# A two-block transformer kernel on one core: slot numbers spread inside the expert loop, two more places for weights, three expert units ahead of the gates, and the next block's first unit ahead of the last four

## The chip, the cores and the metric

The kernel runs on one core of one Trainium2 chip. The metric is device time in microseconds (us), the median of three runs. Matrix products run on TensorE (PE; its weight loads are PEld), elementwise work on VectorE (DVE), ScalarE (ACT) and GpSimd (POOL), and SyncE (SP) issues the loads from memory, which 16 DMA engines carry out.

## The reference

256 tokens of width 1024 pass through two layers of a first block (three kinds of attention, then a mixture of experts) and two layers of a second block (gated linear attention, gMLP and block attention, then a feed-forward part). The change lies in the experts of the first block. All of it is float32.

```python
def grouped_moe(h, router_w, router_b, w_gate, w_up, w_down):
    scores = jax.nn.sigmoid((h @ router_w).astype(jnp.float32))
    ...                       # the best of 4 groups, and in it the best 2 of its 4 experts: gate
    for e in range(N_EXPERTS):                                # 16
        hid = jax.nn.silu(h @ w_gate[e]) * (h @ w_up[e])      # 1024 -> 512
        out = out + gate[..., e:e + 1] * (hid @ w_down[e])    # 512 -> 1024
...
        ffn = grouped_moe(h, router_w, router_b, w_gate[i], w_up[i], w_down[i])
        ple = jax.nn.sigmoid(h @ ple_gate[i]) * (p[i] @ ple_proj[i])
        h = layer_norm(DEEPNORM_ALPHA * h + ffn + ple, ln2_g[i], ln2_b[i])
```

## The kernel before, in words

**Weights come in units of 1 MB.** `weight_plan` lists all units in the order in which they are loaded. A dense unit is split by ACT into a rounded high part and by DVE into the rest (`split_scalar`, `split_vector`, lines 427 to 439), and PE multiplies with three products. An expert unit is used as it is. An expert has six: `gate e 0`, `up e 0`, `gate e 1`, `up e 1` (two halves of the inner dimension for the first two matrices) and `down e 0`, `down e 1`. `add_experts` puts the down units of expert e behind the gate and up units of expert e + 1, which is the order in which PE takes them.

**Places.** A unit lands in one of 13 places: three raw ones, the three high and three low parts that the splits otherwise fill (`weights_at_hi`, `weights_at_lo`), the parameters' place (AT_PARAMS) and three stretches of the arena, AT_A, AT_PLE and AT_GAINED, where the first block's working data lie at other times. `assign_places` (line 348) chooses while the program is built: for each unit of the plan the allowed place with the smallest `free_from`, the first of them on a tie. An expert unit leaves its own plan number there; a dense unit leaves its number less 2.2 at its raw place and its number at the two places of its split. At a layer's first expert unit the four special places are given numbers that stand for when they become free. For a layer's last units some places are left out, so that the next block's loads find theirs free.

**The load queue.** `sync_program` walks through the plan on SP. `load_unit` (line 417) waits until the former unit of the place has been used up (PE's semaphore for an expert unit, DVE's split for a dense one in a raw place) or, for the first use of a special place, until the data there are done with; then it issues the load. `before_unit` issues parameters ahead of certain units. SP does this strictly in the plan's order. In the middle of it stands, once for each layer, a wait for the flag of the second pass, which is run only if an expert has over 64 tokens.

**Feed.** `Feed` (line 394) has ACT and DVE split dense units ahead of their use, three at most; `behind_experts(1)` has them split the next block's first unit, in the last round of the expert loop.

**The expert stage on PE** (`tensor_experts`, line 1469). It projects the four `ple gate` units, between them the router and the counts that number each expert's tokens (`slot`). Then it turns the slot numbers (`slot T`), spreads each expert's row over all partitions (`spread`, 16 matmuls; ACT and DVE copy them to `slot_b` in the arena), picks the tokens of a group of four experts into 64 slots each (`pick`, which needs the 0/1 columns that POOL makes by comparison in `hot_columns`) and enters the loop. Round e holds: first half of gate and up of expert e; transposes of expert e - 1's hidden rows; adding of expert e - 2's rows to the tokens (`add_to_tokens`, with 0/1 rows that POOL makes in `hot_rows`); second half of gate and up; in every fourth round the next group's pick; the down product of expert e - 1. After the loop comes the norm (`norm_vector`, line 690), and with it the next block.

Of the kernel before, what the change touches and what calls it, by code (L numbers as in the profile page):

```python
# [13 lines left out]
P = 128  # L14
# [28 lines left out]
N_CONST = 1272 + SLOTS + 16  # L43
COL_INV1, COL_INV2, COL_SIGN, COL_NHALF, COL_PART, COL_STEP = range(6)
# [53 lines left out]
def weight_plan(a):  # L98
# [20 lines left out]
    for l in range(DEPTH):  # L119
        w = a["w_in"][l]  # L120
        if l > 0:
            cols("mla 0", w, 0)
        pair("diff q", w, MLA_W)
        pair("diff k", w, MLA_W + 512)
        if l == 0:
            cols("mla 0", w, 0)
        cols("mla 1", w, 256, MLA_W - 256)
        for i, name in enumerate(("sb q", "sb k", "sb v")):
            cols(name, w, MLA_W + 3 * DIFF_W + 256 * i)
        halves("diff v", w, MLA_W + 1024)  # L130
        for i in (1, 2, 3, 0):
            rows(f"w_o {i}", a["w_o"][l], 256 * i)
        rows("ple proj", a["ple_proj"][l], 0)
        for i in range(4):
            cols(f"ple gate {i}", a["ple_gate"][l], 256 * i)

        add_experts(plan, a, l)
    for l in range(DEPTH):
        w = a["w_in_2"][l]
        pair("gla v", w, GV)  # L140
# [23 lines left out]
def add_experts(plan, a, l):  # L164
    for e in range(N_EXP + 1):
        for i in range(2 if e < N_EXP else 0):
            for n in ("gate", "up"):
                w = a["w_" + n][l, e].rearrange("(p k) n -> p k n", p=P)
                plan.append((f"{n} {e} {i} {l}", w[:, 4 * i:4 * i + 4, :], 4, 512))
        for i in range(2 if e > 0 else 0):  # L170
            w = a["w_down"][l, e - 1][256 * i:256 * i + 256, :]
            plan.append((f"down {e - 1} {i} {l}", w.rearrange("(k p) n -> p k n", p=P), 2, D))
# [86 lines left out]
def build(nc, a, out):  # L259
    with ExitStack() as ctx:  # L260
# [77 lines left out]
        N_PLACE = NRAW + 2 * NSPLIT + 4  # L338
        AT_A, AT_PARAMS, AT_PLE, AT_GAINED = range(N_PLACE - 4, N_PLACE)

        def place_of(i):
            if i < NRAW:
                return raw[:, i, :]
            if i < NRAW + 2 * NSPLIT:
                return (whole_hi, whole_lo)[(i - NRAW) // NSPLIT][:, (i - NRAW) % NSPLIT, :]
            return (mem(11264, UNIT), pslot, mem(4096, UNIT), mem(6144, UNIT))[i - AT_A]

        def assign_places():
# [3 lines left out]
            for u, (name, *_) in enumerate(plan):  # L352
                if not of_expert(name):
# [20 lines left out]

        unit_place = assign_places()
# [16 lines left out]
        before_experts = [sum(u.u < place[f"gate 0 0 {l}"] for u in dense_units) for l in range(DEPTH)] + [len(dense_units)]  # L392
# [24 lines left out]
        def load_unit(sp, u):  # L417
# [3 lines left out]
            elif u.raw >= AT_A:  # L421
                l = int(u.name[-1])
                sp.wait_ge(*(sig.at("ps", f"mla y {l}"), sig.at("norm_dve", f"ln1 {l} new1"),
                             sig.at("moe_dve", f"h and ple {l}"), sig.at("norm_dve", f"ln1 {l} new1"))[u.raw - AT_A])
# [1020 lines left out]
        slot_b = mem(0, N_EXP * S).rearrange("p (e s) -> p e s", e=N_EXP)  # L1445
# [16 lines left out]
        from_slot = flat2(opb[1])[:, 512:768]  # L1462
# [6 lines left out]
        def tensor_experts(pe, l):  # L1469
# [41 lines left out]
            pe.wait_ge(*sig.at("route_dve", n_("slots")))  # L1511
            b = banks.take(pe, n_("slot T"), "dve_took", among=4)
            for t in range(NT):
                last = transpose(pe, PS[0:16, b, t * P:(t + 1) * P], slot[:, t, :])
            last.then_inc(*sig.mark("ps", n_("slot T")))
            pe.wait_ge(*sig.at("dve_took", n_("slot T")))
            for e_ in range(0, N_EXP, 2):
                b = banks.take(pe, n_(f"spread {e_}"), "act_took" if e_ % 4 else "dve_took", among=4)
# [5 lines left out]
            def pick(group):  # L1524

                pe.wait_ge(*sig.at("moe_pool", n_(f"columns {group}")))
# [18 lines left out]
            def gate_and_up(e_, i):  # L1545
# [4 lines left out]
                if e_ % GROUP == i == 0:  # L1550
                    pe.wait_ge(*sig.at("act_took", n_(f"pick {e_ // GROUP} 2")))
                    pe.wait_ge(*sig.at("dve_took", n_(f"pick {e_ // GROUP} 3")))
# [31 lines left out]
            def add_to_tokens(e_):  # L1584
                pe.wait_ge(*sig.at("moe_pool", n_(f"rows {e_}")))
                pe.wait_ge(*sig.at("dve_took", n_(f"down {e_}")))
                for t in range(NT):
                    for part in range(2):
                        for half in range(2):
                            r = slice(SLOTS * half, SLOTS * half + SLOTS)  # L1590
                            last = pe.matmul(PS[:, 4 + 2 * t + half, :], from_slot[r, t * P:(t + 1) * P], y_e[part][r, e_ % 2, :],  # L1591
                                             start=e_ == 0 and part == 0, stop=e_ == N_EXP - 1 and part == 1)
                    if t == 0 and e_ == N_EXP - 1:
                        last.then_inc(*sig.mark("ps", n_("ln2") + " t0"))
# [3 lines left out]
            pick(0)  # L1598
            banks.turn = 0
            for t in range(NT):  # L1600
                banks.hold(pe, n_("ln2") + f" t{t}", (4 + 2 * t, 5 + 2 * t), "dve_took")
            for e_ in range(N_EXP + 1):
# [4 lines left out]
                if e_ > 1:  # L1607
                    add_to_tokens(e_ - 2)
                if e_ < N_EXP:
# [11 lines left out]
        def scalar_experts(act, feed, l):  # L1621
# [26 lines left out]
            for e_ in range(2, N_EXP, 4):  # L1648
                act.wait_ge(*sig.at("ps", n_(f"spread {e_}")))
                act.activation(slot_b[:, e_:e_ + 2, :], one_bank(banks.of(n_(f"spread {e_}")), 2), ACT.Copy).then_inc(  # L1650
                    *sig.mark("act_took", n_(f"spread {e_}")))
# [31 lines left out]
            for e_ in range(N_EXP + 1):  # L1683
# [6 lines left out]
                if e_ == N_EXP:  # L1690
# [65 lines left out]
        def vector_experts(dve, feed, l):  # L1756
# [18 lines left out]
            counts_vector(dve, l)  # L1775
            feed(n_("ple gate 3"))
            gate_rows(2)
            gate_rows(3)
            dve.wait_ge(*sig.at("ps", n_("slot T")))
            dve.tensor_copy(gT[:, :], PS[0:16, banks.of(n_("slot T")), 0:S]).then_inc(*sig.mark("dve_took", n_("slot T")))  # L1780
            for e_ in range(0, N_EXP, 4):
                dve.wait_ge(*sig.at("ps", n_(f"spread {e_}")))
                dve.tensor_copy(slot_b[:, e_:e_ + 2, :], one_bank(banks.of(n_(f"spread {e_}")), 2)).then_inc(
                    *sig.mark("dve_took", n_(f"spread {e_}")))
            dve.wait_ge(*sig.at("ple_dve", n_("gated 3")))
            for t in range(NT):
                dve.scalar_tensor_tensor(h[:, t, :], h[:, t, :], ALPHA, ple[:, t, :], ALU.mult, ALU.add).then_inc(
                    *sig.mark("moe_dve", n_("h and ple")))

            def pick(group):  # L1790
# [6 lines left out]
                dve.tensor_copy(gate_of(group), PS[:, banks.of(name), 0:GROUP]).then_inc(*sig.mark("dve_took", name))  # L1797

# [14 lines left out]
            pick(0)  # L1813
            for e_ in range(N_EXP + 1):
                if e_ > 0:
                    turn_hidden(e_ - 1)
                if e_ < N_EXP and e_ % GROUP == 2 and e_ + 2 < N_EXP:
                    pick(e_ // GROUP + 1)
                if e_ == N_EXP:
# [6 lines left out]
        def gpsimd_experts(pool, l):  # L1826
            n_ = lambda name: f"{name} {l}"

            def hot_columns(group):
                for t in range(NT):  # L1830
                    for j in range(GROUP):
                        e_ = GROUP * group + j
                        last = pool.tensor_scalar(to_slot[:, t, j, :], const[:, C_IOTA:C_IOTA + SLOTS], slot[:, t, e_:e_ + 1],
                                                  None, ALU.is_equal)
                last.then_inc(*sig.mark("moe_pool", n_(f"columns {group}")))

            def hot_rows(e_):
                pool.tensor_scalar(from_slot, slot_b[:, e_, :], col(COL_PART), None, ALU.is_equal).then_inc(
                    *sig.mark("moe_pool", n_(f"rows {e_}")))

            pool.wait_ge(*sig.at("route_dve", n_("slots")))
            hot_columns(0)
            pool.wait_ge(*sig.at("ps", n_("pick gate 0")))
            hot_columns(1)
            pool.wait_ge(*sig.at("act_took", n_("spread 14")))
            pool.wait_ge(*sig.at("dve_took", n_("spread 12")))
            hot_rows(0)
            for e_ in range(1, N_EXP):
                if e_ % GROUP == 0 and e_ // GROUP + 1 < N_EXP // GROUP:
                    pool.wait_ge(*sig.at("ps", n_(f"pick gate {e_ // GROUP}")))  # L1850
                    hot_columns(e_ // GROUP + 1)
                pool.wait_ge(*sig.at("ps", n_(f"add {e_ - 1}")))
                hot_rows(e_)
            pool.wait_ge(*sig.at("route_dve", n_("flag")))
# [772 lines left out]
```

## Time and profile before

| | us |
|---|---|
| three runs | 1776.35, 1781.26, 1782.07 |
| median | 1781.26 |
| the profiled execution | 1781.88 |
| its span | 1780.6 |
| mean granted TensorE clock in it | 0.976 of full |

The page gives the busy time of each engine and the chain of work that ended last. Its shares are means over the span. The expert stages of the two layers lie at about 205 to 447 us and 620 to 864 us; for them the views of a stretch of time are of more use than the page.

### The profile page before, as it was taken

To read this page: it belongs to the slowest core of one execution; us is meant where nothing else is said; L and a number is where in the kernel's file an instruction comes from. 1 tells how busy PE (TensorE), PEld (TensorE's weight loads), DVE (VectorE), ACT (ScalarE), POOL (GpSimd) and SP (SyncE) were. 2 spreads that over 40 slices of the span, in tenths; PEclk is the share of its full clock that TensorE was granted. 3 is DMA by queue.
4 is the path that set the end of the run, shared out by engine and by line. 5 is a ranking of instruction groups with operands and counts; after the bars stand their busy time and mean duration, and the time that the engine had idled before them with its cause. 6 is when DMAs were issued, how large, how long until landed. Compare 5 with 4: busy or idle time off the path is not lost.

```text
span 1780.6 us, 25951 instructions
## 1 busy us (share of the span) xinstructions
PE 1682.7 (95%) x11072; PEld 1311.6 (74%) x11072; DVE 872.8 (49%) x1137; ACT 719.7 (40%) x1082; POOL 91.9 (5%) x152
## 2 busy tenths in 40 slices
PE   5899999997899999998799999999999999999998
PEld 4787844332887853443598899799989889989997
DVE  4786611001566711110564756655566475565555
ACT  3475411111457511111364544444446444444443
POOL 1000101100000111100001000000000100000000
PEclk9899999999899999999899999999999999999999
DMA  7434699999533689999663455465546436645552
GB/s 212 149 104 172 274 418 417 417 417 371 172 134 110 259 344 416 417 417 416 215 202 120 145 187 205 142 222 190 189 126 210 147 115 212 209 146 201 187 187 88
DMA packets 193111, 413.13 MB, mean 232 GB/s; under 512 B 16416, under 2 KB 130848, under 8 KB 176608
## 3 DMA queue, kind: packets, MB, share of 16 engines
q1 hardware_dynamic: 191904, 409.83, 63.8%
q10 hardware_dynamic: 1088, 1.57, 0.4%
q8 instruction: 92, 1.51, 0.3%
q14 instruction: 27, 0.22, 0.0%
HBM read 409.54 MB, written 1.84 MB: 231 GB/s over the span
## 4 chain that ended last, share of the span: by engine, by line
PE 80%; DMA 11%; DVE 6%; ACT 1%; issue 1%; POOL 0%; SPq 0%; DVEq 0%; ACTq 0%
PE PS L459 10%; PE PS L463 10%; PE PS L460 10%; PE PS L1557 9%; PE PS L467 8%; PE PS L470 8%; PE PS L471 8%; DMA weights_at_lo<-in_w_up 5%; PE PS L1579 3%; DMA weights_raw<-in_w_in 3%; DMA arena<-in_w_up 3%; PE PS L1532 2%; PE PS L486 2%; DVE weights_lo L439 2%; PE PS L1591 1%
## 5 line engine op out<-in xcount | busy, mean ns | idle before, releaser
L439 DVE TENSOR_TENSOR weights_lo<-weights_raw,weights_hi 128x1024 fp32r<-128x1024 f32 x368 | 431.6, 1216 | 219.8 <-ACT weights_hi L432 219.4
L459 PE MATMUL PS<-hT_hi,weights_hi 128*128 128x256 f32 (+1 forms) x1488 | 424.3, 285 | 16.4 <-ACT weights_hi L432 11.5
L432 ACT ACTIVATE weights_hi<-weights_raw 128x1024 fp32r<-128x1024 f32 x368 | 365.5, 1045 | 150.4 <-PE PS L471 73.3
L463 PE MATMUL PS<-hT_hi,weights_lo 128*128 128x256 f32 (+1 forms) x1488 | 421.6, 283 | 2.9 <-DVE weights_lo L439 2.9
L460 PE MATMUL PS<-hT_lo,weights_hi 128*128 128x256 f32 (+1 forms) x1488 | 421.4, 283 | 0.0
L459 PEld LDWEIGHTS PS<-hT_hi,weights_hi 128*128 128x128 f32 (+1 forms) x1488 | 283.5, 191 | 23.7 <-issue 19.8
L463 PEld LDWEIGHTS PS<-hT_hi,weights_lo 128*128 128x128 f32 (+1 forms) x1488 | 283.2, 190 | 4.9 <-DVE weights_lo L439 4.2
L460 PEld LDWEIGHTS PS<-hT_lo,weights_hi 128*128 128x128 f32 (+1 forms) x1488 | 283.5, 191 | 2.0
L467 PE MATMUL PS<-weights_hi,opa_hi 128*128 128x512 f32 x384 | 152.8, 398 | 1.3 <-DVE opa_lo L669 1.1
L470 PE MATMUL PS<-weights_lo,opa_hi 128*128 128x512 f32 x384 | 152.0, 396 | 0.0
L471 PE MATMUL PS<-weights_hi,opa_lo 128*128 128x512 f32 x384 | 151.9, 396 | 0.0
L1809 DVE SCALAR_TENSOR_TENSOR expert_rows_lo<-PS,small,expert_rows_hi 128x512 fp32r<-128x512 f32 x32 | 24.0, 751 | 215.5 <-ACT expert_rows_hi L1679 215.5
L467 PE MATMUL PS<-weights_hi,hT_hi 128*128 128x256 f32 (+2 forms) x384 | 121.1, 315 | 2.8 <-DVE hT_lo L669 2.6
L470 PE MATMUL PS<-weights_lo,hT_hi 128*128 128x256 f32 (+2 forms) x384 | 119.5, 311 | 0.2
L471 PE MATMUL PS<-weights_hi,hT_lo 128*128 128x256 f32 (+2 forms) x384 | 119.5, 311 | 0.0
L1557 PE MATMUL PS<-weights_at_hi,picked 128*64 128x512 f32 x224 | 101.6, 596 | 8.4 <-DMA weights_at_lo<-in_w_up 8.4
L1557 PE MATMUL PS<-weights_at_lo,picked 128*64 128x512 f32 x224 | 103.3, 605 | 5.3 <-DMA arena<-in_w_up 5.3
L1557 PE MATMUL PS<-weights_raw,picked 128*64 128x512 f32 x272 | 96.2, 610 | 4.5 <-DMA weights_raw<-in_w_up 3.7
L1557 PE MATMUL PS<-arena,picked 128*64 128x512 f32 x224 | 88.5, 604 | 0.2
L467 PEld LDWEIGHTS PS<-weights_hi,opa_hi 128*128 128x128 f32 x384 | 72.2, 188 | 18.7 <-DVE opa_lo L669 1.6
L471 PEld LDWEIGHTS PS<-weights_hi,opa_lo 128*128 128x128 f32 x384 | 72.3, 188 | 17.4
L470 PEld LDWEIGHTS PS<-weights_lo,opa_hi 128*128 128x128 f32 x384 | 72.3, 188 | 15.6
(319 smaller groups left out, 2377.7 us busy)
## 6 DMA issues: line engine op xcount, KB each, us to landing
weights_raw<-in_w_in SPq DMA_DIRECT2D x80, 1024.0 KB, 5.7
weights_raw<-in_w_ff SPq DMA_DIRECT2D x64, 1024.0 KB, 5.2
weights_raw<-in_w_up SPq DMA_DIRECT2D x18, 1024.0 KB, 15.4
arena<-in_w_down SPq DMA_DIRECT2D x18, 1024.0 KB, 20.3
weights_raw<-in_w_gate SPq DMA_DIRECT2D x16, 1024.0 KB, 21.4
weights_at_hi<-in_w_gate SPq DMA_DIRECT2D x16, 1024.0 KB, 20.6
weights_at_lo<-in_w_up SPq DMA_DIRECT2D x16, 1024.0 KB, 19.7
arena<-in_w_gate SPq DMA_DIRECT2D x14, 1024.0 KB, 21.2
```

Of the source, the lines that this page charges most:

```text
L432: act.activation(u.flat[0][:, c:e], u.x[:, c:e], ACT.Copy).then_inc(*sig.mark("w_hi", u.u, i))
L439: dve.tensor_tensor(u.flat[1][:, c:e], u.x[:, c:e], u.flat[0][:, c:e].bitcast(F32), ALU.subtract).then_inc(*sig.mark("w_lo", u.u, i))
L459: pe.matmul(o, w[0], x[0], start=start, stop=False)
L460: pe.matmul(o, w[0], x[1], start=False, stop=False)
L463: return pe.matmul(o, w[1], x[0], start=False, stop=stop)
L467: pe.matmul(o, x[0], w[0], start=start, stop=False)
L470: pe.matmul(o, x[0], w[1], start=False, stop=False)
L471: return pe.matmul(o, x[1], w[0], start=False, stop=stop)
L486: return pe.transpose(o, i, const[0:n, C_IDENT:C_IDENT + n])
L1532: last = pe.matmul(PS[:, b, j * S:(j + 1) * S], h_split[part][:, t, 2 * kk + j, :], to_slot[:, t, :, :].rearrange("p e s -> p (e s)"), sta ...
L1557: last = pe.matmul(PS[SLOTS * j:SLOTS * j + SLOTS, b, :], x, w[j][:, k, :], start=i == k == 0, stop=i == 1 and k == 3)
L1579: last = pe.matmul(PS[SLOTS * half:SLOTS * half + SLOTS, b, :], hid_e[e_ % 2][:, 2 * i + k, :], w[:, k, 512 * half:512 * half + 512], star ...
```

## The change

1. Slot numbers are spread inside the loop, two experts in each odd round, and DVE compares them where they lie in PSUM; `slot_b` goes. The columns are made by DVE too, two instructions for a group instead of eight on POOL. The picks come straight behind `ple gate 3`.
2. The space of `slot_b` becomes two more places, AT_LOW and AT_HIGH.
3. The first three expert units of a layer (N_EARLY) stand in the plan behind `ple gate 0`, ahead of gates 1 to 3.
4. The last four (N_LATE: the down units of experts 14 and 15) stand behind the next block's first unit, which ACT and DVE split one round earlier.
5. The second half of gate and up may wait for picks 2 and 3, the first half only for 0 and 1. The adds take the high parts of both tiles first, then the low parts.

```diff
@@ weight_plan, layer loop of the first block
         if l > 0:
             cols("mla 0", w, 0)
+            plan += late
...
-        for i in range(4):
+        experts = expert_units(a, l)
+        cols("ple gate 0", a["ple_gate"][l], 0)
+        plan += experts[:N_EARLY]
+        for i in range(1, 4):
             cols(f"ple gate {i}", a["ple_gate"][l], 256 * i)
-
-        add_experts(plan, a, l)
+        plan += experts[N_EARLY:-N_LATE]
+        late = experts[-N_LATE:]
...
@@ place_of
-            return (mem(11264, UNIT), pslot, mem(4096, UNIT), mem(6144, UNIT))[i - AT_A]
+            return {AT_A: mem(11264, UNIT), AT_LOW: mem(0, UNIT), AT_HIGH: mem(2048, UNIT), AT_PARAMS: pslot,
+                    AT_PLE: mem(4096, UNIT), AT_GAINED: mem(6144, UNIT)}[i]
@@ assign_places
-                    dense, left = dense + 1, 0
+                    dense += 1
                     continue
                 if left == 0:
-                    left = 6 * N_EXP
-                    free_from[AT_A], free_from[AT_PARAMS], free_from[AT_GAINED], free_from[AT_PLE] = -1, u - 4.5, u - 4.4, u + 0.5
-                    held[AT_A] = held[AT_PARAMS] = held[AT_GAINED] = held[AT_PLE] = None
+                    left, v = 6 * N_EXP, place[f"ple gate 3 {name[-1]}"] + 1
+                    for i, at in ((AT_A, -1), (AT_LOW, -1), (AT_HIGH, -1), (AT_PARAMS, v - 4.5), (AT_GAINED, v - 4.4),
+                                  (AT_PLE, v + 0.5)):
+                        held[i], free_from[i] = None, at
+                d = before_experts[int(name[-1])] % NSPLIT
                 allowed = [i for i in range(N_PLACE) if (left > 12 or i != AT_PARAMS) and
-                           (left > 12 or (i in (AT_A, AT_PLE, AT_GAINED)) == (left <= 3))]
+                           (left > 10 or i not in (NRAW + d, NRAW + NSPLIT + d)) and
+                           (left > 12 or (i in IN_ARENA) == (left <= len(IN_ARENA)))]
                 at = min(allowed, key=lambda i: free_from[i])
@@ load_unit: the first use of AT_LOW and AT_HIGH waits for "mla y", as that of AT_A
...
@@ tensor_experts, the loop
+                if e_ == 1:
+                    pe.wait_ge(*sig.at("dve_took", n_("slot T")))
+                if e_ % 2:
+                    spread(e_ - 1)
                 if e_ < N_EXP:
                     gate_and_up(e_, 1)
@@ scalar_experts, vector_experts, the loop
-                if e_ == N_EXP:
+                if e_ == N_EXP - 1:
                     feed.behind_experts(1)
@@ vector_experts
+            def hot_columns(group):
+                for t in range(NT):
+                    numbers = slot[:, t, GROUP * group:GROUP * group + GROUP]
+                    dve.tensor_tensor(to_slot[:, t, :, :], bcast_mid(const[:, C_IOTA:C_IOTA + SLOTS], GROUP),
+                                      bcast_last(numbers, SLOTS), ALU.is_equal).then_inc(...)
+            def hot_rows(e_):
                 dve.wait_ge(*sig.at("ps", n_(f"spread {e_}")))
+                dve.tensor_scalar(from_slot, one_bank(banks.of(n_(f"rows {e_}")), 2), col(COL_PART), None,
+                                  ALU.is_equal).then_inc(*sig.mark("dve_took", n_(f"rows {e_}")))
@@ sync_program
-            first, ends = NRAW, [place["mla 0 1"] + NRAW, place["gla v0 0"] + NRAW]
+            first, ends = NRAW, [place["diff q1 1"], place["gla q1 0"]]
```

In the second block's plan `gla v0` plays the part of `mla 0` for the second layer's last four units. With N_EARLY = 3 the plan numbers of layer 0 are: `ple gate 0` 16, `gate 0 0` 17, `up 0 0` 18, `gate 0 1` 19, `ple gate 1` to `3` 20 to 22, `up 0 1` 23, and so on to `up 15 1` 111, `mla 0` 112, the last four 113 to 116.

## Rows read from the trace of the kernel before

**Rows 1.** The page's first part: busy us, share of the span, instructions.
```profile
PE 1682.7 (95%) x11072; PEld 1311.6 (74%) x11072; DVE 872.8 (49%) x1137; ACT 719.7 (40%) x1082; POOL 91.9 (5%) x152
```
**Rows 2.** Stretches: us, busy PE, PEld, DVE, ACT, POOL, clock, DMA share, GB/s.
```profile
187.00:216.00 29.00, 27.23 (x235) 26.29 (x235) 21.20 (x51) 11.54 (x14) 3.93 (x9) 0.94 0.94 384
216.00:222.00 6.00, 6.00 (x30) 2.41 (x30) 0.00 (x0) 0.00 (x0) 4.07 (x9) 1.00 0.24 61
222.00:437.00 215.00, 204.44 (x1112) 84.49 (x1110) 22.57 (x40) 30.78 (x54) 20.46 (x31) 0.99 1.02 416
638.50:854.00 215.50, 204.54 (x1112) 84.47 (x1109) 22.57 (x40) 30.78 (x54) 20.46 (x31) 0.99 1.02 415
```
**Rows 3.** The chain around the end of layer 0's experts: start, us, what.
```profile
428.14 13.04 DMA weights_raw<-in_w_in
441.20 1.06 ACT weights_hi L432
...
445.53 1.23 PE PS L1591 x4
...
446.79 1.24 DVE h L693 x2
...
449.80 3.79 PE PS L482 x16
```
**Rows 4.** Instructions in order of time, PE, ACT, DVE, around the last experts.
```profile
436.84 1.94 PE L1579 MATMUL PS<-arena 128*64 128x512 f32 x8 [0.55 <-DMA arena<-in_w_down]
...
431.58 0.69 ACT L1679 ACTIVATE expert_rows_hi<-PS,small 128x512 fp32r<-128x512 f32 x1 [2.84 <-PE PS L1579]
...
432.30 0.75 DVE L1809 SCALAR_TENSOR_TENSOR expert_rows_lo<-PS,small,expert_rows_hi 128x512 fp32r<-128x512 f32 x1 [8.04 <-ACT expert_rows_hi L1679]
```
**Rows 5.** SP's issues in layer 0: `gate 0 0`, `up 0 1`, `gate 2 1`.
```profile
168.47 0.58 SPq L425 DMA_DIRECT2D arena<-in_w_gate  x1
...
185.18 0.43 SPq L425 DMA_DIRECT2D arena<-in_w_up  x1
...
219.54 0.33 SPq L425 DMA_DIRECT2D arena<-in_w_gate  x1
```
**Rows 6.** Line 629 (`mla y`), 150 to 200 us: ns min/median/max, first and last start.
```profile
L629 PE MATMUL PS<-arena x8: 379/379/430, 159.9 to 160.9; 128*64 128x256 f32 x8
```
**Rows 7.** Line 425, the one issue at 184.3 us, into an empty queue.
```profile
L425 SPq DMA_DIRECT2D weights_raw<-in_w_up x1: 340/340/340, 184.3 to 184.3; - x1
...
DMA to landing us min/median/max: 4.9/4.9/4.9
```
**Rows 8.** ACT in order of time: the splits of `ple gate 1` and `2`.
```profile
180.84 3.91 ACT L432 ACTIVATE weights_hi<-weights_raw 128x1024 fp32r<-128x1024 f32 x4
```
**Rows 9.** The chain ahead of layer 0's experts.
```profile
204.51 0.12 PE PS L470
...
204.78 0.61 ACT arena L1638
...
209.14 5.56 PE PS L1532 x32
214.70 1.05 PE PS L1541 x32
...
215.85 6.19 PE PS L1557 x27
```
**Rows 10.** POOL and DVE in order of time: the columns, and an operation of 128x256.
```profile
201.21 3.78 POOL L1833 TENSOR_SCALAR opb_hi<-const,arena 128x64 fp32r<-128x64 f32 x8 [23.82 <-DVE second_pass_flags L1754]
...
227.42 0.42 DVE L1802 TENSOR_TENSOR arena<-arena,PS 128x256 f32<-128x256 f32 x1 [11.46 <-ACT arena L1669]
```
**Rows 11.** The chain ahead of layer 1's experts.
```profile
620.11 0.61 ACT arena L1638
...
625.16 6.00 PE PS L1532 x32
```
**Rows 12.** The chain at the end of layer 1's experts.
```profile
863.66 1.24 DVE h L693 x2
```

More of the change, by code:

```diff
@@ L133, in weight_plan @@
         rows("ple proj", a["ple_proj"][l], 0)
-        for i in range(4):
+        experts = expert_units(a, l)
+        cols("ple gate 0", a["ple_gate"][l], 0)
+        plan += experts[:N_EARLY]
+        for i in range(1, 4):
             cols(f"ple gate {i}", a["ple_gate"][l], 256 * i)
-        add_experts(plan, a, l)
+        plan += experts[N_EARLY:-N_LATE]
+        late = experts[-N_LATE:]
     for l in range(DEPTH):
         w = a["w_in_2"][l]
-        pair("gla v", w, GV)
+        if l > 0:
+            cols("gla v0", w, GV)
+        else:
+            cols("gla v0", w, GV)
+            plan += late
+        cols("gla v1", w, GV + 256)
         pair("gla q", w, GQ)
@@ L161, in weight_plan, with expert_units @@
     return plan
-def add_experts(plan, a, l):
+def expert_units(a, l):
+    found = []
     for e in range(N_EXP + 1):
@@ L168, in add_experts @@
                 w = a["w_" + n][l, e].rearrange("(p k) n -> p k n", p=P)
-                plan.append((f"{n} {e} {i} {l}", w[:, 4 * i:4 * i + 4, :], 4, 512))
+                found.append((f"{n} {e} {i} {l}", w[:, 4 * i:4 * i + 4, :], 4, 512))
         for i in range(2 if e > 0 else 0):
             w = a["w_down"][l, e - 1][256 * i:256 * i + 256, :]
-            plan.append((f"down {e - 1} {i} {l}", w.rearrange("(k p) n -> p k n", p=P), 2, D))
+            found.append((f"down {e - 1} {i} {l}", w.rearrange("(k p) n -> p k n", p=P), 2, D))
+    return found
 class Signals:
@@ L336, in of_expert @@
             return name.startswith(("gate ", "up ", "down "))
-        N_PLACE = NRAW + 2 * NSPLIT + 4
-        AT_A, AT_PARAMS, AT_PLE, AT_GAINED = range(N_PLACE - 4, N_PLACE)
+        N_PLACE = NRAW + 2 * NSPLIT + 6
+        AT_A, AT_LOW, AT_HIGH, AT_PARAMS, AT_PLE, AT_GAINED = range(N_PLACE - 6, N_PLACE)
+        IN_ARENA = (AT_A, AT_LOW, AT_HIGH, AT_PLE, AT_GAINED)
         def place_of(i):
@@ L373, in assign_places @@
             return found
+        before_experts = [sum(not of_expert(p[0]) for p in plan[:place[f"ple gate 3 {l}"] + 1]) for l in range(DEPTH)] + [len(plan)]
         unit_place = assign_places()
@@ L391, in build @@
         dense_units = [u for u in units if not u.expert]
-        before_experts = [sum(u.u < place[f"gate 0 0 {l}"] for u in dense_units) for l in range(DEPTH)] + [len(dense_units)]
+        before_experts[-1] = len(dense_units)
         class Feed:
@@ L422, in load_unit @@
                 l = int(u.name[-1])
-                sp.wait_ge(*(sig.at("ps", f"mla y {l}"), sig.at("norm_dve", f"ln1 {l} new1"),
-                             sig.at("moe_dve", f"h and ple {l}"), sig.at("norm_dve", f"ln1 {l} new1"))[u.raw - AT_A])
+                sp.wait_ge(*{AT_A: sig.at("ps", f"mla y {l}"), AT_LOW: sig.at("ps", f"mla y {l}"),
+                             AT_HIGH: sig.at("ps", f"mla y {l}"), AT_PARAMS: sig.at("norm_dve", f"ln1 {l} new1"),
+                             AT_PLE: sig.at("moe_dve", f"h and ple {l}"),
+                             AT_GAINED: sig.at("norm_dve", f"ln1 {l} new1")}[u.raw])
             sp.dma_start(u.whole, plan[u.u][1]).then_inc(*sig.landing(f"raw{u.raw}_loaded", u.u))
@@ L1510, in tensor_experts, with turn_slots, spread @@
             project_tiles(pe, (n_("ple gate 3"),), hT, "act_took", among=4)
[L1511 to L1518, printed above, removed]
+            def turn_slots():
+                b = banks.take(pe, n_("slot T"), "dve_took", among=4)
+                for t in range(NT):
+                    last = transpose(pe, PS[0:16, b, t * P:(t + 1) * P], slot[:, t, :])
+                last.then_inc(*sig.mark("ps", n_("slot T")))
+            def spread(e_):
+                b = banks.take(pe, n_(f"rows {e_}"), "dve_took", among=4)
                 for j in range(2):
@@ L1524, in pick @@
             def pick(group):
-                pe.wait_ge(*sig.at("moe_pool", n_(f"columns {group}")))
+                pe.wait_ge(*sig.at("moe_dve", n_(f"columns {group}")))
                 for kk in range(KD // 2):
@@ L1584, in add_to_tokens @@
             def add_to_tokens(e_):
[L1585 to L1588, printed above, removed]
+                pe.wait_ge(*sig.at("dve_took", n_(f"rows {e_ - e_ % 2}")))
+                for part in range(2):
+                    pe.wait_ge(*(sig.at("dve_took", n_(f"down {e_}")) if part else sig.at("moe_act", n_(f"down {e_}"))))
+                    for t in range(NT):
                         for half in range(2):
                             r = slice(SLOTS * half, SLOTS * half + SLOTS)
[L1591 to L1594, printed above, removed]
+                            last = pe.matmul(PS[:, 4 + 2 * t + half, :], from_slot[r, e_ % 2, t * P:(t + 1) * P],
+                                             y_e[part][r, e_ % 2, :], start=e_ == 0 and part == 0,
+                                             stop=e_ == N_EXP - 1 and part == 1)
+                        if t == 0 and part == 1 and e_ == N_EXP - 1:
+                            last.then_inc(*sig.mark("ps", n_("ln2") + " t0"))
                 last.then_inc(*sig.mark("ps", n_(f"add {e_}")))
@@ L1598, in tensor_experts @@
             pick(0)
+            turn_slots()
             banks.turn = 0
@@ L1647, in scalar_experts @@
                 take_gate(i)
[L1648 to L1651, printed above, removed]
             def pick(group):
@@ L1775, in vector_experts @@
             counts_vector(dve, l)
+            def hot_columns(group):
+                for t in range(NT):
+                    numbers = slot[:, t, GROUP * group:GROUP * group + GROUP]
+                    dve.tensor_tensor(to_slot[:, t, :, :], bcast_mid(const[:, C_IOTA:C_IOTA + SLOTS], GROUP),
+                                      bcast_last(numbers, SLOTS), ALU.is_equal).then_inc(
+                        *sig.mark("moe_dve", n_(f"columns {group}")))
+            dve.wait_ge(*sig.at("route_dve", n_("slots")))
+            hot_columns(0)
             feed(n_("ple gate 3"))
@@ L1778, in vector_experts @@
             gate_rows(3)
-            dve.wait_ge(*sig.at("ps", n_("slot T")))
-            dve.tensor_copy(gT[:, :], PS[0:16, banks.of(n_("slot T")), 0:S]).then_inc(*sig.mark("dve_took", n_("slot T")))
-            for e_ in range(0, N_EXP, 4):
+            def hot_rows(e_):
                 dve.wait_ge(*sig.at("ps", n_(f"spread {e_}")))
[L1783 to L1788, printed above, removed]
+                dve.tensor_scalar(from_slot, one_bank(banks.of(n_(f"rows {e_}")), 2), col(COL_PART), None,
+                                  ALU.is_equal).then_inc(*sig.mark("dve_took", n_(f"rows {e_}")))
             def pick(group):
@@ L1813, in vector_experts @@
             pick(0)
+            dve.wait_ge(*sig.at("ps", n_("slot T")))
+            dve.tensor_copy(gT[:, :], PS[0:16, banks.of(n_("slot T")), 0:S]).then_inc(*sig.mark("dve_took", n_("slot T")))
+            dve.wait_ge(*sig.at("ple_dve", n_("gated 3")))
+            for t in range(NT):
+                dve.scalar_tensor_tensor(h[:, t, :], h[:, t, :], ALPHA, ple[:, t, :], ALU.mult, ALU.add).then_inc(
+                    *sig.mark("moe_dve", n_("h and ple")))
             for e_ in range(N_EXP + 1):
@@ L1826, in gpsimd_experts @@
         def gpsimd_experts(pool, l):
[L1827 to L1854, printed above, removed]
+            pool.wait_ge(*sig.at("route_dve", f"flag {l}"))
         again_x = mem(6144, 2048).rearrange("p (k s) -> p k s", k=KD)
```

16 lines of the change are left out of this document (10 added, 6 removed).

## The prediction, made before the change was run

> **What bounds the kernel now.** I read the page first, then the stretches, the chain of waits around each expert stage, and SP's issues. The page gives PE 95% of the span [rows 1], and that share is an average over stages. In the two expert stages the stretches say something else: from 222 to 437 us the DMA engines are full (share 1.02, 416 GB/s) while PE is busy 204.4 of 215 us, and the second layer repeats it [rows 2]. One unit is 1 MB, so 1,048,576 B at 416 GB/s is 2.52 us, and six units an expert make 15.1 us. The stage therefore ends when its last megabyte has landed. What decides is how long the DMA engines stood idle before, and there the stretches show a hole: 216 to 222 us at a share of 0.24, after 187 to 216 us at 0.94. The end of the stage has another wait: the last landing lets PE start at 436.84, yet the norm's first step starts at 446.79 [rows 3, 4]. Between them the chain holds the landing of the next block's first unit at 441.2, its split on ACT and DVE, and only behind that the last expert's rows and the last adds on PE.
>
> **The places, where it is decided.** SP issues the loads in plan order and waits, before each, for its place. `assign_places` takes the place with the smallest `free_from`, and an expert unit leaves its own plan number there. I worked the new plan through for layer 0. `ple gate 0` is unit 16; units 17, 18 and 19 (`gate 0 0`, `up 0 0`, `gate 0 1`) take AT_A, AT_LOW and AT_HIGH, which then stand at 17, 18 and 19. Units 20 to 22 are `ple gate 1` to `3` and leave the raw places at 17.8, 18.8 and 19.8 (number minus 2.2). AT_PARAMS stands at 23 - 4.5 = 18.5, AT_GAINED at 18.6. Unit 23 is `up 0 1`, the fourth quarter of expert 0, and the smallest number is 17: it gets AT_A, which holds `gate 0 0`. So SP waits, with every later load behind it, until PE has finished the first half of expert 0. Before the change this unit went into GAINED and was out at 185.2 us; only the third unit of expert 2 waited for `gate 0 0`, and that issue stands at 219.54 [rows 5]. Layer 1 gives the same assignment.
>
> **Head of the stage, step by step.** (1) The three early units wait for `mla y`, whose last matmul groups start at 159.9 to 160.9 [rows 6], so they go at about 161.4, and `ple gate 1` behind them at about 162.7. A lone load takes 4.9 us from issue to landing [rows 7], the following ones 2.5 each: 166.3, 168.8, 171.3, then the gates at about 174 to 181, with up to 1.9 more for strided loads. ACT begins the splits of gates 1 and 2 at 180.84 and works on them for 3.91, so gate 3 isn't wanted before 184.7 [rows 8]. The cost is nothing as long as these 4 to 5 us of slack hold. Nothing then stands in the DMA queue from about 181.
> (2) PE. Its last `ple gate 3` matmul ends at 204.76 (ACT is released there); the picks began at 209.14, took 5.56 and the gate picks 1.05 [rows 9]. The spreading and its two waits leave this path, so the picks start at about 204.8, if the columns are ready. They are: GpSimd's eight comparisons took 3.78 us from 201.21, the two on VectorE have 128x256 elements each and the nearest row is 0.42 [rows 10], so about 0.9 from 201.1. The picks take between 4.0 (32 matmuls of 256 columns at the 0.12 us steps of the chain's rows just before) and 5.6 as measured; I take 4.0, since the wait that preceded them goes. With 1.05, half a microsecond for DVE's copy, and 3.65 for the first half of expert 0 (215.85 to the release at 219.54), PE is done at about 213.9. That is 5.7 us earlier than before.
> (3) SP issues `up 0 1` at 213.9; it lands at 218.8. So the DMA engines stood idle from 181 to 214, where before they had moved eleven units.
> (4) Behind it come plan numbers 24 to 116, 93 units with the next layer's `mla 0` among them, and 1 MB of norm parameters. 94 MB at 2.52 are 236.9, and 0 to 1.9 for the strided `mla 0` (it took 4.4 behind the last expert unit, 441.2 less 436.8). The last down unit lands at 455.7 to 457.6, where it was 436.8. (The same count for before: 219.54 + 4.9 = 224.4, and 84 MB to 436.8, 2.53 each.) No further hole: the next unit that waits is `down 0 1` (for `gate 0 1`), five units deep in the queue, that is 12.5 us of cover against 3.7 us of PE work, or 7.4 at the lower clock.
>
> **Tail.** The last landing is followed by 1.94 of PE (second half of the down product), 0.69 of ACT, 0.75 of DVE [rows 4] and the low parts of one tile, about 0.7: 4.3 us with hand-overs, where it was 10.0. The next block's unit is landed and split some 8 us before. So the norm starts at 460.0 to 461.9, against 446.79: layer 0 loses 13.2 to 15.1.
> The clock of PE there is open: the 16 filler matmuls took 3.79 [rows 3], twice what the higher clock would give, behind 6.7 us without work (438.8 to 445.5). With the shorter wait the norm's first transposes could come up to 2.5 us earlier. Bounds 0 and -2.5; I take -1.2.
>
> **Layer 1.** ACT takes `ple gate 3` at 620.11, and the picks started at 625.16 [rows 11]. By the same sum 620.1 + 4.0 + 1.05 + 0.5 + 3.65 = 629.3, landing 634.2, plus 236.9 to 239.4 (94 MB at this layer's 415 GB/s [rows 2] and the 1.9) and 4.3: norm at 875.4 to 877.9, against 863.66 [rows 12]. It loses 11.7 to 14.2, less the same 1.2.
>
> **Edits at nothing.** Spreading in the loop adds 16 matmuls (2.6 us a layer before, so the same now) and eight PSUM comparisons of 128x512, priced between a 0.42 and a 0.75 us row [rows 4, 10], 3 to 6 us on a DVE that is busy 22.6 of 215 [rows 2]. PE has the slack: 204.4 us of work against a stage of 240. The new wait for `slot T` in expert 1 is met 10 us earlier. The adds, high parts first, and the half-way start after two picks are hidden by the stall on `up 0 1`. If that cover went, all of these would be within 3 us a layer. The shifted end of SP's first part moves the flag's branch ahead of `diff q1`, whose issue waits for the norm anyway: 0 to -1 us, taken as 0.
>
> **Sum.** 14.1 + 13.0 - 2.4 = 24.7 us. The profiled execution took 1781.88 (span 1780.6), so 1806.6 for it; that execution lies 0.6 above the median of the three runs, on which it is 1806.
>
> **The skill against the rows.** A row gives 4.9 us for a load into an empty queue. The Trainium skill, DMA: Bandwidth & Descriptors, section "Anatomy of one DMA", says that the DMA engines themselves never wait for a semaphore, the issuing sequencer does, and fits 2.0 us plus the bytes at 436 GB/s for one DMA (fitted on another issue path). That rule speaks against this change, since a wait on SP holds all loads, not one. By its figures the load is an estimated 4.4 us and the sum 0.9 us smaller over two layers; the row is used.
>
> **Rivals.**
> A. The early wait isn't there or doesn't bind, and the change does what its places allow. For it: three units out before the gates, two more places, the picks 5 us earlier. The stream then gains two units (5.0), the hole at 216 (5.8) and a small one, 1.3; `mla 0` ahead costs 2.5 to 4.4, the tail gives 5.7: 13.4 to 15.3 us a layer, 28.7 for both at the middle, 1753 in all. It decides if unit 23 gets any place that is free by 185 us. Against it is the comparison 17 < 17.8.
> B. The same, but PE becomes the bound because its clock drops in the many waits. In the stretch from 222 to 437 it granted 0.99 although PE waited for loads [rows 2], which speaks against. PE has 240 - 204 - 3 = 33 us of slack, so it decides only if more than 33 us of work are lost to 1.2 GHz; a loss of 43 would add 10 a layer: 1826. The Trainium skill, TensorE: Matmul & The Clock Gate, "HAM oscillation", describes just such groups of matmuls between waits for DMAs, each starting at the low clock.
> C. Loss and gain nearly cancel: the wait binds, but the first half of expert 0 comes some 10 us earlier than I have it. Nothing on PE can be skipped ahead of it. 1781.
>
> **Chances.** Forecast 0.83, A 0.06, B 0.06, C 0.05. About 0.3% (5 us) is what a measurement of this kernel can tell from no change. Slower 0.89, same 0.04, faster 0.07. The forecast's own bounds are + 19.9 (both layers at their least, 13.2 and 11.7, the clock's 5.0 in full) and + 32.5 (15.1 and 14.2, nothing from the clock, the picks 1.6 slower in both): 1801 to 1814. The loop's own additions, priced at up to 3 us a layer, and a measurement's few us widen it to 1797 to 1818.
>
> **What would show it.** Right: no SP issue between about 168 and 214 us, then `arena<-in_w_up` released by the expert matmuls; the DMA share near zero from 181 to 214; PE waiting about 5 us for that landing, and for loads through every expert; the last adds 4 us behind the last landing instead of 9. Wrong: `up 0 1` issued near 185 us; a DMA share of 1.0 before 200 us; a first expert matmul not near 210 us; or PE without waits for loads, with long stretches at half the clock.

## The result, and the profile after

| | before | after |
|---|---|---|
| median | 1780.8 us (1776.35 to 1782.07, 4 runs) | 1812.8 us (1811.4 to 1814.5, 4 runs) |
| ratio, 95% interval | | 1.0185 [1.0165, 1.0204] |
| span of the profiled execution, mean clock | 1780.6 us, 0.976 | 1812.0 us, 0.974 |

The changed kernel is slower by 32 us; 24.7 were forecast (1806, range 1797 to 1818). The page's first part shows nothing of it: PE has 11 us more at a lower clock, and POOL's column work is gone [rows 1].

```profile
PE 1693.9 (93%) x11072; PEld 1307.1 (72%) x11072; DVE 884.8 (49%) x1161; ACT 714.7 (39%) x1074; POOL 34.8 (2%) x56
```

SP's issues of layer 0 show it at once: start, duration, line, unit's place and source. The three early units go at 161.4, the gates behind them, and then there is nothing until 213.84; before, the third line here went at 185.18 [rows 5].

```profile
161.41 0.34 SPq L445 DMA_DIRECT2D arena<-in_w_gate  x1
...
162.75 8.50 SPq L445 DMA_DIRECT2D weights_raw<-in_ple_gate  x3
213.84 0.34 SPq L445 DMA_DIRECT2D arena<-in_w_up  x1
```

The stretches, in the columns of [rows 2]: almost no bytes move from 181 to 213.8. Behind that the queue is as full as it was (415 GB/s), and PE has less to do than before in the same stretch, at a clock of 0.96 to 0.97 instead of 0.99.

```profile
181.00:213.80 32.80, 31.87 (x283) 28.77 (x280) 25.66 (x58) 15.01 (x17) 0.00 (x0) 1.00 0.01 1
222.00:437.00 215.00, 198.78 (x1053) 82.61 (x1051) 27.55 (x48) 28.82 (x50) 0.00 (x0) 0.97 1.02 417
216.50:458.00 241.50, 218.86 (x1136) 89.83 (x1136) 32.16 (x54) 32.66 (x56) 0.00 (x0) 0.96 1.02 415
```

The chain of waits ahead of layer 0's experts (start, us, what), which answers to [rows 9]: the picks begin 4.5 us earlier than before and are shorter. PE's first 16 matmuls of expert 0 release SP, and the next 16 wait for what SP then loads. Layer 1, below, repeats it [rows 11].

```profile
204.65 3.83 PE PS L1552 x32
208.48 1.05 PE PS L1561 x32
...
210.16 3.67 PE PS L1577 x16
...
213.84 4.84 DMA arena<-in_w_up
...
218.82 6.34 PE PS L1577 x16
```
```profile
637.62 3.82 PE PS L1552 x32
...
643.12 3.67 PE PS L1577 x16
...
646.80 5.01 DMA arena<-in_w_up
```

The chain at the end of both expert stages answers to [rows 3, 12]. The split of the next block's unit is gone from it, and the norm (L713) starts at 462.99 and 895.09: 16.2 us later than before in layer 0 and 31.4 at the end of layer 1, so 15.2 more. From there to the end of the span are 916.9 us in both kernels, so the whole difference lies ahead of it.

```profile
439.51 15.85 DMA arena<-in_w_down
...
455.50 5.40 PE PS L1599 x16
...
460.92 0.70 ACT expert_rows_hi L1701
...
461.75 1.22 PE PS L1611 x6
...
462.99 1.24 DVE h L713 x2
...
466.81 3.57 PE PS L502 x16
```
```profile
891.04 1.96 PE PS L1599 x8
...
895.09 1.24 DVE h L713 x2
```

### The profile page after: what moved, and what is told of

It is laid out like the page before. It is cut to its first block, busy times and chain, and to the rows that moved or that the text cites. A ratio compares the mean times of both kernels' runs of the same rounds, so it can differ in the third digit from the quotient of the medians.

```text
span 1812.0 us, 25877 instructions
## 1 busy us (share of the span) xinstructions
PE 1693.9 (93%) x11072; PEld 1307.1 (72%) x11072; DVE 884.8 (49%) x1161; ACT 714.7 (39%) x1074; POOL 34.8 (2%) x56
## 4 chain that ended last, share of the span: by engine, by line
PE 74%; DMA 17%; DVE 6%; ACT 1%; issue 1%; SPq 1%; POOL 0%; ACTq 0%; DVEq 0%
PE PS L479 10%; PE PS L483 10%; PE PS L480 10%; PE PS L487 8%; PE PS L490 8%; PE PS L491 8%; PE PS L1577 6%; DMA arena<-in_w_up 6%; DMA weights_at_lo<-in_w_up 4%; PE PS L1599 2%; DMA arena<-in_w_down 2%; PE PS L1552 2%; DMA weights_at_lo<-in_w_down 1%; PE PS L506 1%; DVE weights_lo L459 1%; DMA weights_at_hi<-in_w_up 1%
## 5 line engine op out<-in xcount | busy, mean ns | idle before, releaser
L1577 PE MATMUL PS<-arena,picked 128*64 128x512 f32 x352 | 152.3, 637 | 21.9 <-DMA weights_raw<-in_w_up 11.0
L1577 PE MATMUL PS<-weights_raw,picked 128*64 128x512 f32 x256 | 117.9, 604 | 6.4 <-DMA weights_at_hi<-in_w_up 5.4
L1577 PE MATMUL PS<-weights_at_hi,picked 128*64 128x512 f32 x192 | 96.9, 652 | 14.0 <-DMA weights_at_lo<-in_w_up 14.0
L1831 DVE TENSOR_TENSOR arena<-arena,PS 128x256 f32<-128x256 f32 x32 | 13.5, 421 | 165.9 <-ACT arena L1691 165.9
L1577 PEld LDWEIGHTS PS<-arena,picked 128*64 128x64 f32 x352 | 43.7, 145 | 69.0 <-issue 67.1
L1577 PE MATMUL PS<-weights_at_lo,picked 128*64 128x512 f32 x176 | 89.7, 658 | 2.7 <-DMA arena<-in_w_up 2.6
```

Source lines behind the costliest of these rows:

```text
L1577: last = pe.matmul(PS[SLOTS * j:SLOTS * j + SLOTS, b, :], x, w[j][:, k, :], start=i == k == 0, stop=i == 1 and k == 3)
```

## The experiments

The theory: the early expert units leave their own low plan numbers on AT_A, AT_LOW and AT_HIGH, an expert unit is then given AT_A, which stays occupied until PE has finished expert 0's first half, and SP holds every later load behind that wait. The rivals: the early units themselves (three loads ahead of the gates), the loop, or PE's clock.

**1. No early units.** Everything else stays; no place is then occupied by a unit with a number under the gates'.

```diff
-N_EARLY, N_LATE = 3, 4
+N_EARLY, N_LATE = 0, 4
```

> The change with N_EARLY = 0: no expert unit ahead of the gates, all else as in the change. Theory (the load queue stands still because `up 0 1` is given AT_A, which is held by `gate 0 0`): with no early units the smallest number for the fourth unit belongs to a raw place, nothing blocks, the next load that waits for `gate 0 0` is the 15th. Stream 12.2 us earlier than before the change, `mla 0` and parameters ahead of the last down +4, last landing to norm 4.9: norm of layer 0 at about 433.5 against 446.8, 13.3 a layer, 1754 us (1749 to 1760). Rival 1 (the loop's added work on PE and DVE costs the time): stays near 1808 to 1813, since that work is all still there. Rival 2 (`mla 0` and the late down units cost it): stays near 1805 to 1813, they are all still there too.

Measured: 1756.8 us (1753.5 to 1759.3), 0.9875 [0.9854, 0.9896] of before. 56 us come back, and the rest of the change is a gain of 22. SP never stands still as it did: `up 0 1` goes to a raw place at 184.40 (second line), and fourteen expert units are out before 213.6, where the changed kernel had three.

```profile
168.55 0.58 SPq L445 DMA_DIRECT2D arena<-in_w_gate  x1
...
184.40 0.33 SPq L445 DMA_DIRECT2D weights_raw<-in_w_up  x1
...
205.23 0.43 SPq L445 DMA_DIRECT2D weights_at_lo<-in_w_up  x1
```

The stretch from 181 to 213.8 us has a DMA share of 0.85 instead of 0.01.

```profile
181.00:213.80 32.80, 31.71 (x286) 29.08 (x285) 25.84 (x58) 15.17 (x18) 0.00 (x0) 1.00 0.85 331
```

**2. Early units, but another number.** The loads keep their early order; only what they leave behind in their place is changed, so that these places come up for reuse behind `ple gate 3` and not ahead of it.

```diff
-                held[at], free_from[at] = u, u
+                held[at], free_from[at] = u, max(u, place[f"ple gate 3 {name[-1]}"] + 0.5)
```

> The change with its three early units, but each leaves the number of `ple gate 3` plus one half at its place instead of its own, so that `up 0 1` goes to a raw place. Theory: the assignment alone was at fault; 1754 us, within 2 us of the run with N_EARLY = 0, because the same 14 places are full before the first half of expert 0 is done, whether three of them were filled early or late. If the early units are worth what two more megabytes ahead look like (2 units of 2.5 us a layer), 1744. Rival 1 and 2: 1805 to 1813.

Measured: 1759.3 us (1756.9 to 1760.0), 0.9887 [0.987, 0.9904]. The order of loads is the changed kernel's, and 53 of the 56 us are back: the number does the harm, and if the early loads cost anything, it is too little to be told from none: kernel 2 is 2.5 us slower than kernel 1, a little over the 2 us expected. They gain nothing either. The SP rows carry both facts, the early issue of `gate 0 0` and `up 0 1` in a raw place without a long wait:

```profile
161.59 0.34 SPq L445 DMA_DIRECT2D arena<-in_w_gate  x1
...
184.38 0.34 SPq L445 DMA_DIRECT2D weights_raw<-in_w_up  x1
```

**3 and 5. One and two early units.** The assignment then holds a later unit: `up 1 1` with one, `gate 1 0` with two.

```diff
-N_EARLY, N_LATE = 3, 4
+N_EARLY, N_LATE = 1, 4          # experiment 5: 2, 4
```

> The change with N_EARLY = 1. The numbers then are 17 for AT_A, 15.8, 16.5, 16.6, 16.8 for raw 0, AT_PARAMS, AT_GAINED, raw 1, and AT_LOW and AT_HIGH free: seven units go before the queue stands (at `up 1 1`), against three in the change. Theory: the stream restarts at the same moment, four units (10.0 us) further on: 1812.8 - 20 = 1792.7 (1789 to 1796). If what counts were only whether the queue stops at all and for how long DMA engines idle before 214 us regardless of units, it would stay near 1812.

> The change with N_EARLY = 2. Numbers 17 and 18 for AT_A and AT_LOW, 16.8 for raw 0, AT_HIGH free: four units go before the queue stands (at `gate 1 0`), one more than in the change. Theory: 2.5 us a layer better, 1812.8 - 5 = 1807.8 (1805 to 1811). A theory by which the early units help for themselves would have it worse than the change.

Measured: 1792.6 us, 1.0074 [1.0057, 1.009], and 1808.7 us, 1.0158 [1.014, 1.0176]. Both within 1 us of what was expected. The held issues (one unit, two units):

```profile
186.24 0.33 SPq L445 DMA_DIRECT2D weights_raw<-in_w_gate  x1
213.59 0.33 SPq L445 DMA_DIRECT2D arena<-in_w_up  x1
```
```profile
184.57 0.34 SPq L445 DMA_DIRECT2D weights_raw<-in_w_up  x1
214.20 0.33 SPq L445 DMA_DIRECT2D arena<-in_w_gate  x1
```

Counting the expert units issued before the first half of expert 0 is done (about 214 us) gives a line. A unit is 2.53 us of the queue, and there are two layers, so 5.06 us a unit:

| early units | issued before the wait ended | time | step by the count | step measured |
|---|---|---|---|---|
| 3 | 3 | 1812.8 | | |
| 2 | 4 | 1808.7 | 1 x 5.06 = 5.1 | 4.1 |
| 1 | 7 | 1792.6 | 3 x 5.06 = 15.2 | 16.1 |
| 0 | 14 | 1756.8 | 7 x 5.06 = 35.4 | 35.8 |

These kernels did not all run on one chip. By their ratios to the kernel before on the same chip (1.0185, 1.0158, 1.0074, 0.9875, times 1780.8 us) the steps are 4.8, 15.0 and 35.4 us, which is the count to 0.3 us.

**4. The wait alone, on the kernel before.** Nothing of the change is in it; `up 0 1` is sent to AT_A.

```diff
-                at = min(allowed, key=lambda i: free_from[i])
+                at = AT_A if name.startswith("up 0 1 ") else min(allowed, key=lambda i: free_from[i])
```

> The kernel before the change, with one place forced: `up 0 1` of each layer goes to AT_A (held by `gate 0 0`) instead of AT_GAINED. Theory: SP stands from about 184.7 to 219.5 us; at 224.4 the fourth unit lands where it was the thirteenth: 9 units or 22.7 us, less the 1.3 us hole, 21.4 a layer: 1780.8 + 43 = 1824 (1818 to 1828). Rivals 1 and 2 (loop, late units): no effect, 1781, since nothing of either is in it.

Measured: 1825.3 us (1823.3 to 1830.8), 1.0269 [1.0244, 1.0293]: +46.5 us by one unit's place, where 43 were expected (the spans of the two profiles, 1823.7 and 1780.6, differ by 43.1). The issue stands right behind the first half of expert 0, which here comes at the old kernel's time (chain of waits):

```profile
208.60 5.55 PE PS L1532 x32
214.15 1.05 PE PS L1541 x32
215.31 3.67 PE PS L1557 x16
218.99 0.33 SPq L425
```
```profile
187.00:216.00 29.00, 27.25 (x233) 25.98 (x233) 20.77 (x48) 11.04 (x13) 4.46 (x10) 0.94 0.12 52
```

**6 and 7. What the other parts are worth.** Kernel 6 is the kernel before with the change's loop (spreading, columns, picks, adds) and its old places, plan and tail. Kernel 7 has the loop and the two places, the plan without early and late units, and the old split of the next block's unit.

```diff
+N_EARLY, N_LATE = 0, 0          # 6 and 7
...
+                allowed = [i for i in range(N_PLACE) if i not in (AT_LOW, AT_HIGH) and ...   # 6 alone
...
+                if e_ == N_EXP:         # 6 and 7: the next unit split in the last round, as before
```

> The kernel before with only the first part of the change: spreading in the loop, comparisons on VectorE, picks behind `ple gate 3`, adds and first half as in the change; places, plan and the split of the next block's unit as before. Theory: the first half of expert 0 ends at 213.9 instead of 219.5, the load that waits for it goes 5.7 us earlier, the stream's hole at 216 us closes: 5.7 to 7 us a layer, 1767 to 1770 us. Rival 1 (the added work in the loop costs): 1781 or slower.

> As the run before plus the two more places (no early units, the last four units ahead of the next block's first, split in the last round as before). Theory: last down lands at about 424.6 in layer 0, `mla 0` 4.4 later, norm 5.6 behind that: 434.6, 12.2 a layer: 1756.5 us (1752 to 1761), so the moved last four and the earlier split are worth about 2 us in all. If PE is the bound by now (it started at 210.2 with 215 us of work: 425), the places bring less: 1760 to 1765.

Measured: 1770.1 us, 0.9944 [0.9924, 0.9964]; 1758.6 us, 0.9872 [0.9851, 0.9893]. The loop is worth 11 us, the two places 11.5 more. The late units and the early split, the difference between kernel 7 and kernel 1, are worth nothing that the times can tell: the ratios are 0.9872 and 0.9875. The traces show a little, below.

**8. One megabyte out of the way.** Kernel 1 with the norm parameters issued behind `down 15 1`, no longer ahead of `down 15 0`.

```diff
-            if name == "down 15 0":
+            if name == ("diff q0" if l else "gla v1") and of_expert(plan[place[f"{name} {l}"] - 1][0]):
+                l = 0 if l else 1
```

> The change with N_EARLY = 0, and the 1 MB of norm parameters issued behind `down 15 1` instead of ahead of `down 15 0`. Theory: the last down lands 2.6 us earlier, the parameters land 2.6 behind it and aren't read before 6 us behind it: up to 2.6 us a layer better than with N_EARLY = 0, 1749 (1747 to 1753). If PE rather than the load stream has become the bound of the stage, no gain: 1754.

Measured: 1754.4 us (1753.6 to 1755.5), 0.9857 [0.984, 0.9874]: the number named for PE as the bound. That is still 2.4 us under kernel 1, which had run on another chip; so both ran once more, on one chip:

> The change without its three early units, once more, so that it stands on the same chip as the next kernel. In the first run it took 1756.8 us, 0.9875 of the kernel before. If that ratio is a property of the kernel, it comes again within 0.003.

> The same, with the norm parameters of the next block issued behind the last unit of expert 15. It took 1754.4 us on another chip. If the stream of units sets the end of the experts, it is 3 to 7 us faster than its neighbour without the move (the parameter loads' share of the queue, twice). If TensorE sets it, as its chain from 210 us on without a gap over 3 us says, the two agree within 3 us.

Measured: 1755.5 us, 0.9868 [0.985, 0.9885], and 1755.4 us, 0.9855 [0.9838, 0.9871]: the times can't tell them apart. The chain at the end of layer 0, kernel 8 first (its second profile), then kernel 1 (its first): in kernel 8 the last load that PE waits for lands at 425.75, and the last 16 down matmuls (L1599, from 430.04) wait for none, so from there on PE's work sets the end. In kernel 1 the last landing, 431.84, still sets it. The norm starts at 435.75 and 435.94.

```profile
413.84 11.91 DMA arena<-in_w_down
...
425.79 1.96 PE PS L1599 x8
...
430.04 3.61 PE PS L1599 x16
...
435.75 1.24 DVE h L713 x2
```
```profile
414.96 16.88 DMA arena<-in_w_down
...
431.89 1.96 PE PS L1599 x8
...
435.94 1.24 DVE h L713 x2
```

The norm's start alone misleads here, because the same kernel's stage ends up to 4.1 us apart in two profiles: 435.94 and 434.23 in kernel 1, 431.64 and 435.75 in kernel 8. Nearly all of that distance is there before the moved megabyte could matter, when `up 15 0` lands and PE starts expert 15 (PE in order of time, kernel 1, then kernel 8, the profiles of the two chains above):

```profile
411.10 0.61 PE L1577 MATMUL PS<-weights_at_lo,picked 128*64 128x512 f32 x1 [0.98 <-DMA weights_raw<-in_w_up]
```
```profile
412.71 0.61 PE L1577 MATMUL PS<-weights_at_lo,picked 128*64 128x512 f32 x1 [0.94 <-DMA weights_raw<-in_w_up]
```

From this start to the norm's it takes 24.8 and 24.9 us in kernel 1's two profiles, and 23.0 in both of kernel 8's; layer 1 has 24.9, 24.8 and 23.0, 23.0. So the move gives about 1.8 us a layer of the 2.6 that it frees, and then PE's work is the bound. (Kernel 2, with kernel 1's end, has 25.8 and 24.8, so a single value can be off by 1. Kernel 7 has 26.8 and 25.8: the late units and the early split seem worth 1 to 2 us a layer.) Two layers make 3.7 us, of which the times show between 0.1 (the medians on one chip) and 3.2 (the ratios of the first runs, 0.9875 and 0.9857): too little to be told from a measurement's spread, and less than a pure stream would give. Kernel 1, the changed kernel with one number changed, is 1.3% faster than the kernel before and is the version to keep.

## Why the prediction was right, and what it missized

**Places.** Right. `up 0 1` is issued when the first half of expert 0 is done, and not before; kernels 1 to 5 move this one fact in five ways, and the time follows.

**Head.** Right to 0.2 us: picks 204.65 (204.8 forecast) and 3.83 long (4.0), issue 213.84 (213.9), landing 218.69 (218.8). The gates behind the early units were landed in time, and kernel 2 shows no cost of them that can be told.
The Trainium skill, DMA: Bandwidth & Descriptors, section "Anatomy of one DMA", gave an estimated 4.4 us for this load; the rows have 4.84 and 5.01, so the row of the kernel before (4.9) was the better guide. (The difference of 0.5 is 1.0 us over two layers, where the prediction has 0.9.) Its other rule, that a wait sits in the issuing sequencer and not in the DMA engines, is what the trace shows: one wait, and 33 us at a share of 0.01.

**Stream.** Too short by 1.4 us in layer 0: the last landing comes at 458.1 (440.0, the issue, and 18.1 to landing), where 455.7 to 457.6 were forecast. No further long hole came, as forecast. In layer 1, from issue to the last landing at 891.0, it took 244.2 where 241.8 to 244.3 were forecast, 1.2 over the middle. Two steps of layer 0 stand out: `down 15 0` landed 6.2 us behind the unit ahead of it, with the norm parameters between them (the same step was 5.1 in the kernel before), and one unit early in the stream took 3.75 instead of 2.5. Together they are 2.3 us over the count, so the rest was a little faster than counted. Why these two were slow stays open.

**Tail.** 4.9 us in layer 0 and 4.1 in layer 1, against 4.3. In layer 0 the last 16 down matmuls took 5.40 us, because they ran at the lower level of the clock, behind a wait of 2.05 us. That was no term of the sum. So PE did not wait for the last landing there, as the prediction had it: it started at the landing before (455.36) and had not got that far when the last one came.

```profile
455.50 5.37 PE L1599 MATMUL PS<-arena 128*64 128x512 f32 x16 [2.05 <-DMA arena<-in_w_down]
```
```profile
456.40:459.80 3.40, 3.40 (x10) 0.82 (x8) 0.00 (x0) 0.00 (x0) 0.00 (x0) 0.50 0.61 202
```

**Clock.** This step failed: 1.2 us a layer were taken off because the norm's first transposes would come earlier. ACT takes them 7.86 and 8.35 us behind the norm's start, in layers 0 and 1, against 7.69 and 7.46 before, so they come later. PE's wait ahead of the last adds did shrink, from 6.7 us to 0.9, but the adds are 1.2 us of work, and behind them PE waits 3.6 us (layer 0), where it waited 2.2 before. The 16 filler matmuls (L502) then start 3.8 us behind the norm and not 3.0, and they took 3.57 us, against 3.79 [rows 3], nearly all of it at a granted clock of 0.50. Only the eight transposes behind them ran at the higher level in layer 0 (after, then before; in layer 1 they took 1.61):

```profile
466.81 3.57 PE L502 MATMUL PS<-const 128*128 128x128 f32 x16 [3.63 <-issue]
470.21 1.04 PE L506 MATMUL PS<-const,h 128*128 128x128 f32 x8
```
```profile
453.38 1.91 PE L486 MATMUL PS<-const,h 128*128 128x128 f32 x8
```

What these gained, the later start had cost: from the norm's start to the issue of the load behind the next block's parameters layer 0's chain needs 15.1 us, and 15.2 before.

**Layer 1's head.** 1.3 us later than forecast, and the attention stage ahead of it can have lost that: a stretch at half the clock lasts 10.2 us there, and 6.8 in the kernel before. The 3.4 us more at half speed are an estimated 1.7 us of work at most. Why the stretch is longer isn't shown.

```profile
507.60:517.80 10.20, 9.81 (x47) 8.40 (x46) 1.19 (x2) 0.63 (x2) 0.00 (x0) 0.50 0.33 104
```
```profile
493.10:499.90 6.80, 6.80 (x33) 5.46 (x32) 0.00 (x0) 0.28 (x1) 0.00 (x0) 0.50 0.49 154
```

**The sum.** 24.7 + 2.0 (layer 0: stream 1.4, tail 0.6) + 2.3 (layer 1: head 1.3, stream 1.2, tail -0.2) + 2.4 (clock) = 31.4, which is the difference of the spans. Nearly all the misses have one sign. Layer 0's last landing (by 0.5), its tail and the start of layer 1's picks lie outside what the text allowed. Each layer lost more than its stated bounds, 16.2 us for 13.2 to 15.1 and 15.2 for 11.7 to 14.2; the total stays under the upper bound of 32.5 only because that bound held 3.2 us for slower picks, which did not come (3.83 us, 4.0 forecast). That the time lies in the narrower range, 1801 to 1814, is in so far luck.

**Rivals.** A, that the wait doesn't bind, would have been 1753; with the wait taken away (kernels 1, 2) it is 1757 and 1759. Its sum counted the stream alone; the last pair of kernels shows PE taking over as the bound close to that. B, PE's clock as the bound: the clock did fall, to 0.96 in the stage, but the queue stayed full and the units' count explains the time to 1 us. C, cancelling, needed an earlier first half; there was none.

## What to carry to other kernels

Where one engine issues all loads in order, a load that has to wait for its buffer costs everything behind it: price it as the units that could have gone in the meantime times the queue's time for one, here 5.06 us for each over two layers. When units are moved in such an order, recheck what the planner takes from their position; a number that means both "loaded then" and "free from then" is wrong as soon as a unit is loaded long before it is used. And once the stream has been given its head start, count the other engine's work before you move the next megabyte: here moving the last four units, the early three or the norm parameters was worth nothing that the times could tell. Where a gain is that small, measure it in the traces from an event that the edit can't have touched, and in more than one profile.

## What the runs showed of the chip beyond that

PE fell to the lower level after waits of a few us in the middle of a busy stage, and stayed there for some us of work. After 5.01 us without work the second half of expert 0's gate and up, 16 matmuls, took 6.33 us, where the first half had taken 3.65:

```profile
210.16 3.65 PE L1577 MATMUL PS<-arena,picked 128*64 128x512 f32 x16 [0.32 <-issue]
218.82 6.33 PE L1577 MATMUL PS<-arena,picked 128*64 128x512 f32 x16 [5.01 <-DMA arena<-in_w_up]
```
```profile
217.40:224.20 6.80, 5.38 (x14) 1.88 (x16) 0.00 (x0) 0.00 (x0) 0.00 (x0) 0.50 1.01 428
```

It did not follow every wait: layer 0's experts have six waits of 2.0 to 2.7 us, and behind four of them (ahead of 285.24, 360.53, 421.04 and 455.50) the clock fell to 0.50, behind two (2.26 us ahead of 238.88, 2.67 us ahead of 345.48) it stayed at 1.00. Such a loss is hidden while the loads are the bound, as here, and shows in the one place where the work behind the wait is the last of the stage (at 455.5 us, shown under Tail).
